# Forming the upper levels of a table of turns in the up projection instead of the output projection

**Profile.** The page is one execution under the profiler, slowest core; times in us unless marked ns, Lnnn a source line. Parts: engine busy times, 40 slices in busy tenths (PEclk is TensorE's granted clock), DMA queues, the critical chain, the costliest instruction groups (busy, mean ns, idle before and its releaser), DMA issues.

```text
span 2399.5 us, 39218 instructions
## 1 busy us (share of the span) xinstructions
PE 2237.3 (93%) x12384; PEld 1937.2 (81%) x12384; DVE 1642.0 (68%) x2346; ACT 985.7 (41%) x1361; POOL 621.9 (26%) x697
## 2 busy tenths in 40 slices
PE   5989998949999999989998788897999999999997
PEld 5878875838888888878887788886888888888886
DVE  6676546657888888877776334377888888875555
ACT  4444344324444444444554001154444444444442
POOL 8942000980000000058885222152000000001221
PEclk8999997979999999999998555598999999999999
DMA  4455431526656555557776443253555555556664
GB/s 141 159 165 168 148 123 63 183 87 205 208 183 191 178 189 186 182 169 228 222 224 182 110 94 90 84 191 126 189 186 182 187 189 184 185 187 190 187 188 130
DMA packets 174449, 399.58 MB, mean 167 GB/s; under 512 B 60720, under 2 KB 77232, under 8 KB 174400
## 3 DMA queue, kind: packets, MB, share of 16 engines
q1 hardware_dynamic: 159136, 383.38, 51.5%
q10 hardware_dynamic: 15264, 15.60, 2.0%
HBM read 379.11 MB, written 19.79 MB: 166 GB/s over the span
## 4 chain that ended last, share of the span: by engine, by line
PE 64%; DVE 17%; issue 7%; POOL 5%; SPq 2%; DVEq 2%; ACT 2%; DMA 1%; ACTq 0%; POOLq 0%
PE bank L316 32%; PE bank L315 16%; DVE lo L296 5%; PE bank L1716 4%; DVE cgv L1142 2%; PE bank L312 2%; PE bank L1698 2%; DVE cgv L1139 2%; DVE sumt L330 2%; PE bank L1529 1%; PE bank L1531 1%; PE bank L1530 1%; PE bank L1709 1%; DVE ut L366 1%; PE bank L313 1%
## 5 line engine op out<-in xcount | busy, mean ns | idle before, releaser
L316 PE MATMUL bank<-xx,hi 128*128 128x512 f32 x3540 | 1270.0, 400 | 0.0
L315 PE MATMUL bank<-xx,lo 128*128 128x256 f32 x3540 | 1000.1, 283 | 9.3 <-DVE xx L1434 9.3
L296 DVE TENSOR_TENSOR lo<-raw,hi 128x1024 fp32r<-128x1024 f32 x698 | 875.8, 1286 | 138.5 <-ACT hi L289 129.1
L289 ACT ACTIVATE hi<-raw 128x1024 fp32r<-128x1024 f32 x698 | 711.8, 1053 | 339.0 <-PE bank L316 296.3
L316 PEld LDWEIGHTS bank<-xx,hi 128*128 128x128 f32 x3540 | 672.0, 190 | 154.5
L315 PEld LDWEIGHTS bank<-xx,lo 128*128 128x128 f32 x3540 | 675.8, 191 | 19.4 <-issue 9.5
L316 PE MATMUL bank<-aa,hi 128*128 128x512 f32 x1344 | 474.5, 395 | 0.0
L315 PE MATMUL bank<-aa,lo 128*128 128x256 f32 x1344 | 376.7, 280 | 1.7 <-DVE lo L296 1.7
L316 PEld LDWEIGHTS bank<-aa,hi 128*128 128x128 f32 x1344 | 253.1, 188 | 59.2
L315 PEld LDWEIGHTS bank<-aa,lo 128*128 128x128 f32 x1344 | 253.2, 188 | 4.2 <-DVE lo L296 2.6
L1142 DVE SCALAR_TENSOR_TENSOR cgv<-sumt,par,cgv 128x255 f32<-128x255 f32 x368 | 180.4, 490 | 54.4 <-DVE cgv L1142 26.1
(11 more groups left out here) (300 smaller groups left out, 2052.9 us busy)
## 6 DMA issues: line engine op xcount, KB each, us to landing
raw<-in_up SPq DMA_DIRECT2D x344, 512.0 KB, 3.9
raw<-in_down SPq DMA_DIRECT2D x160, 448.0 KB, 4.2
raw<-in_w_in SPq DMA_DIRECT2D x98, 512.0 KB, 4.0
raw<-in_w_out SPq DMA_DIRECT2D x32, 512.0 KB, 3.3
raw<-in_down SPq DMA_DIRECT2D x32, 512.0 KB, 3.6
raw<-in_glu SPq DMA_DIRECT2D x32, 512.0 KB, 3.7
s_c<-cp ACTq DMA_DIRECT2D x16, 256.0 KB, 4.6
s_pt<-ut ACTq DMA_DIRECT2D x16, 256.0 KB, 4.6
```

Of the source, the lines that this page charges most:

```text
L289: A.activation(hi[:, s, :], raw[:, s, :], ACT.Copy).then_inc(hi_done, 1)
L296: V.tensor_tensor(lo[:, s, :], raw[:, s, :], hi[:, s, :].bitcast(f32), SUB).then_inc(lo_done, 1)
L315: TE.matmul(bank[:, L:], lo[:, s, w], x2[:, k, 0, :], start=False, stop=False)
L316: last = TE.matmul(bank[:, :], hi[:, s, w], x2[:, k, :, :], start=False, stop=k == total - 1)
```

**Old kernel.**

| what | value |
|---|---|
| time, median of three runs | 2402.84 us (2402.01 to 2404.03) |
| the profiled execution's own time | 2401.26 us |
| its span | 2399.5 us |
| TensorE busy | 2237.3 us (93%) |
| VectorE busy | 1642.0 us (68%) |
| ScalarE busy | 985.7 us (41%) |
| GpSimd busy | 621.9 us (26%) |
| chain of work that ended last: TensorE / VectorE / GpSimd | 64% / 17% / 5% |
| L296, the split on VectorE, mean of 698 | 1286 ns |
| TensorE busy between 512 and 526 us | 1.22 us, granted clock 0.50 |

**Computes.**

```python
for layer in range(DEPTH):
    u = rmsnorm(h, norm_mix[layer])
    if layer % 2 == 0:
        h = h + even_mixer(u, w_in[e], ..., w_out[e])      # ends with  concat([hm, hg]) @ w_out
    else:
        h = h + s5_mixer(u, lam_re, lam_im, log_dt, ...)
    h = h + conv_ffn(rmsnorm(h, norm_ffn[layer]), ffn_w_up[layer], ffn_conv_w[layer],
                     ffn_conv_b[layer], ffn_w_down[layer])

def s5_mixer(u, lam_re, lam_im, log_dt, ...):
    ...
    lam_bar = jnp.exp(lam * dt)
    ...   # associative scan over steps: x_t = lam_bar * x_{t-1} + b_bar u_t
```

**Patch.** The squares of the output projection's 16 tiles now follow each other without turns between them. The two units and the parts of levels 16 and 32 come behind the last square, in the same order as before. ScalarE's wait for the table and its store move from behind pair 3 to behind pair 7 of the up projection.

```diff
                         chain(ins)
                     else:
                         ins.then_inc(ssq_ready, 1)
-                if i == 1:
-                    next_unit()
-                if i in (1, 2):
-                    chain(turns(16, (i - 1) * PAIRS // 2, i * PAIRS // 2))
-                if i == 3:
-                    next_unit()
-                if i in (3, 5, 7):
-                    x = (i - 3) // 2
-                    chain(turns(32, x * PAIRS // 4, (x + 1) * PAIRS // 4))
+            next_unit()
+            for x in range(2):
+                chain(turns(16, x * PAIRS // 2, (x + 1) * PAIRS // 2))
+            next_unit()
+            for x in range(3):
+                chain(turns(32, x * PAIRS // 4, (x + 1) * PAIRS // 4))
             turns(32, 3 * PAIRS // 4, PAIRS).then_inc(rot_new, 1)
...
                 up_pair(0, True)
                 if layer == 0:
-                    with a.Fori(1, 4) as i:
+                    with a.Fori(1, 8) as i:
                         up_pair(i, False)
                     a.wait_ge(rot_new, 1)
                     for part, x in enumerate((rot_c, rot_s)):
                         a.dma_start(s5_rot[:, :, part, :].rearrange("k p n -> p k n"),
                                     x[:, :, :].rearrange("p (k m) c -> p k (m c)", m=4)).then_inc(rot_out, 16)
-                    with a.Fori(4, ROT_FREE) as i:
+                    with a.Fori(8, ROT_FREE) as i:
                         up_pair(i, False)
```

**Estimate beforehand.** GpSimd was taken to set the end of the output projection; 17 us from the earlier norm, less 10 in the norm and 3 in the first pairs, gave 4 us gained: 2398.5 us, 2389 to 2407 for 8 in 10.

**Outcome.** Run time stayed within half a per cent, up by 0.16%.

The changed kernel takes 2406.36 us (median of 20 runs, 2404.02 to 2410.16) beside 2402.74 us for the kernel before (20 runs, 2398.69 to 2404.95): a ratio of 1.0016, 95% interval 1.0009 to 1.0023. It is slower by 3.6 us.

What follows compares the result with a forecast made beforehand.

Steps and rivals of the forecast that it cites:

- The backlog of squares goes: End of output projection: without turns between them GpSimd's squares keep up, the last ends near 507.7 us, norm 17 us earlier.
- The norm itself gives back 10 of the 17 us: Norm: sixteen scalings cost 9 us more, four low parts some 3, of which 2.3 was already paid; about 7 left.
- The price of a scaling: Norm on VectorE: a scaling beside a turn takes 0.97 us, against 0.41 alone.
- In the first pairs VectorE needs about 14 us a pair: First up projection pairs: VectorE needs about 14 us instead of near 9 of 11; 3 us estimated lost.
- the excess: First three pairs of the up projection: VectorE has some 9 us too much work beside the remaining turns.
- the hidden half: First pairs: blocks split ahead and the two banks hide about half of VectorE's some 9 us too much.
- The price of a split: VectorE: a split with a turn beside it takes 1.72 us, against a mean of 1.29 over the kernel.
- The store of the table: Up projection: the wait for the table moves from pair 4 to 8, well behind its end, and costs what it did.
- The way to the other side: Up projection: VectorE operations with two SBUF operands slow to 2.4 times, 16 us a pair, 12 lost, 2408 us; slower: 0.20.

**Why the prediction was wrong.**

The prediction was 2398.5 us, a gain of 4 us; the kernel became 3.6 us slower.

In what follows a turn is one of the six parts of the two upper levels, six operations of GpSimd; a scaling is one of the norm's 16 multiplications on VectorE; a split is VectorE's subtraction that gives a weight block's low part; a pair is two tiles of the up projection.

The main cause of the outcome: forming the upper levels costs TensorE about as much in its new place as the wait for GpSimd did in the old one, because the turns read SBUF beside VectorE's operations with two SBUF operands, and each such operation that meets them takes some 0.7 to 1.05 us longer. With the upper levels left out, the kernel took 2382.25 us: in the old place the turns cost 20 us, most of it waiting, and in the new one 24. With fills of zeros in their place, which keep GpSimd busy without reading, it took 2382.40 us.

- *The backlog of squares goes, and the norm starts 17 us earlier.* Right: the norm's reciprocal on VectorE started at 508.79 us instead of 526.46, 17.7 us earlier.
- *The norm itself gives back 10 of the 17 us, so 7 are left when it ends.* Right in sum: the first split behind the norm came at 534.38 us instead of 541.68, 7.3 us earlier. The price of a scaling was a little low: 1.10 us in the mean, where 0.97 was assumed.
- *In the first pairs VectorE needs about 14 us a pair, some 9 us too much in all, of which the blocks split ahead and the two banks hide half; I estimate that 3 us are lost.* This is the step that failed: 11.1 us were lost between pair 0 and pair 3 (a lead of 6.7 us became a lag of 4.4). Both of its terms, the excess and the hidden half, were mis-sized.
- *Of that step, the excess.* The six turns took 56 us of GpSimd (507.5 to 563.9), not 45, and VectorE's operations in these pairs became some 12 us longer, not 9 (an estimate, from the rows beside their undisturbed lengths). The distance from pair 0 to pair 1 was 19.3 us where the kernel before had 11.7. The price of a split, 1.72 us, came from two that began at 500.48 us and took 3.44, but a turn's last operation ended 0.8 us after they began; the rest of the time squares ran beside them. Two splits of the kernel before that each met an operation of a turn took 4.54 us, 2.27 each, and that is what the first pairs then paid (2.15 to 2.27); a convolution step went from 0.48 to 1.17 us.

```profile
483.59 4.54 DVE L296 TENSOR_TENSOR lo<-raw,hi 128x1024 fp32r<-128x1024 f32 x2
484.77 2.28 POOL L687 TENSOR_TENSOR rot_s<-rot_t 128x512 f32<-128x512 f32 x1
```

- *Of that step, the hidden half.* Between these sums TensorE waited 8.4 us for splits (0.8, 1.8 and 5.8). Behind the longest wait its granted clock was 0.54 of 2.4 GHz in the mean from 565 to 570 us, near the level of 1.2 GHz, against 1.00 from 546 to 559 us and again from 570 us; the other 2.7 us of the 11.1 are put down to that, as an estimate. So next to nothing of the delay was hidden in the end. With the turns spread, one to two pairs, one turn delayed VectorE by about 4.1 us, TensorE waited 3.2 of them, and the pair took 4.1 us longer. VectorE had near 1 us of slack in a pair. The rest of its idle time are short waits for its own last result (0.15 to 0.28 us before nearly every convolution step), which a delay doesn't use up.
- *The store of the table, moved from pair 4 to pair 8, costs what it did.* Right: with the store alone put back the kernel took 2406.38 us, beside 2406.36 as changed.
- *The way to the other side: every operation with two SBUF operands slows to 2.4 times, a pair takes 16 us, and the pairs lose 12 us, 2408 us.* Close to what happened, with 1.9 (splits) to 2.9 times (scalings), pairs of 19.3, 14.4 and 12.1 us, and 11.1 us lost.

None of the places tried behind the squares beat the kernel before: with the turns held back until the norm was formed the kernel took 2403.18 us, 3.2 less than as changed, and with the turns spread over eleven pairs 2409.31 us. In the traces, from the start of VectorE's last addition into the residual to the first sum of pair 14, the kernel without the upper levels needed 183.2 us; six turns cost 25.0 us more as changed, 22.6 held back and 26.2 spread (from the fastest run), some 3.8 to 4.4 us a turn.

**What to carry to other kernels.**

Work moved to an idle engine is priced by what it takes from the engine beside it. Here each VectorE operation with two SBUF operands that met a turn's operation (1.05 us alone) took 0.7 to 1.05 us longer. Take such a price from rows in which each operation meets the work that is to be moved: 2.27 us a split stood in the trace before, and 1.72 was read from a stretch that a turn only touched. VectorE's busy share of 82% in undisturbed pairs wasn't 18% of slack; read from the idle column which gaps wait for the bottleneck and which for the engine's own last result. To find what a move is worth at most, leave the moved work out once.

**What the runs showed of the hardware.**

- One for one: beside the turns, scalings of 0.41 us started 1.2 us apart and GpSimd's multiplications went from 1.05 to 1.23 us; beside splits of 1.2 us both took about 2.2 us. The Trainium skill, "SBUF — State Buffer", section "SBUF: two separate sides", calls it an exclusive lock held for the whole instruction; these lengths agree.
- Size doesn't protect: the short operations pay the most for their length, 0.41 to 1.2 us (2.9 times) where a split goes from 1.22 to 2.26 (1.9 times), since each meets a GpSimd operation of its own.
- Beside fills, which only write, one kind of VectorE operation was slowed: the multiplication by a scalar with one SBUF operand (L1136), 0.41 us alone and 744 ns in the mean of six; the three that met fills took 1.22, 0.74 and 1.27 us. The two-operand ones kept 480 and 1219 ns. Beside the turns that multiplication went from 413 to 505 ns in the mean of nine.
